# q and k copied in bank order, two log-decay matmuls per head, squares added on VectorE before the column sums

## The diff under test

Transposed q and k go to banks 2, 3, 4, 5 in the order in which they are made; the first pair's scores wait for two copies instead of four, and ScalarE copies v behind q and k instead of ahead of them. The two matmuls with `negtri` for a head become one over 384 columns, with the `negones` matmul behind it. The four squared tiles of a group are added to one on VectorE (two additions), and the column sums take two matmuls instead of eight, behind the first half of the projection. The semaphore `sq_added` replaces `sqs_ready`.

```diff
@@ -754,11 +754,11 @@
 
             pe.wait_ge(S["qk_normed"], 2)
             pe.wait_ge(S["K_evac"], 8)
-            for n in (0, 2, 1, 3):
+            for i, n in enumerate((0, 2, 1, 3)):
                 for m in range(2):
                     for a in range(2):
                         c0 = 512 * (n // 2) + 128 * (2 * (n % 2) + m)
-                        last = nc.tensor.transpose(ps[2 + n][:, 256 * m + 128 * a:256 * m + 128 * a + 128],
+                        last = nc.tensor.transpose(ps[2 + i][:, 256 * m + 128 * a:256 * m + 128 * a + 128],
                                                    qk[:, a, c0:c0 + 128], ident[:, :])
                 last.then_inc(S["qkT_done"], 1)
 
...
@@ -779,9 +779,8 @@
             def add_logs(h):
                 z, Lm = ps[2 + h % 4], attL[h % 2]
                 pe.wait_ge(S["L_ready"], h + 1)
-                mm(z[:, 0:256], negtri[:, :], Lm[:, 0:256], False, False, skip_group_check=True)
-                mm(z[:, 128:256], negones[:, :], Lm[:, 256:384], False, False, skip_group_check=True)
-                mm(z[:, 256:384], negtri[:, :], Lm[:, 256:384], False, True, skip_group_check=True).then_inc(S["zi_done"], 1)
+                mm(z[:, 0:384], negtri[:, :], Lm[:, 0:384], False, False, skip_group_check=True)
+                mm(z[:, 128:256], negones[:, :], Lm[:, 256:384], False, True, skip_group_check=True).then_inc(S["zi_done"], 1)
 
             def values_of_pair(m):
 
...
@@ -820,8 +819,9 @@
                     if n == 3:
                         last.then_inc(S["y5_done"], 1)
 
+            pe.wait_ge(S["qkT_act"], 2)
+            scores_of_pair(0)
             pe.wait_ge(S["qkT_act"], 4)
-            scores_of_pair(0)
             scores_of_pair(1)
             project_v(1, range(0, 4))
             pe.wait_ge(S["ones_ready"], 1)
...
@@ -841,12 +841,12 @@
             values_of_pair(3)
             s5_output_pair(3)
 
-            def sums_of_squares(sq, col, m):
+            def sums_of_squares(sq, col, added):
+                pe.wait_ge(S["sq_added"], added)
                 for a in range(2):
-                    last = mm(ps[7][:, col + a:col + a + 1], sq[:, m, 128 * a:128 * a + 128], ones_col, m == 0 and a == 0, m == 3 and a == 1,
+                    last = mm(ps[7][:, col + a:col + a + 1], sq[:, 0, 128 * a:128 * a + 128], ones_col, a == 0, a == 1,
                               skip_group_check=True)
-                if m == 3:
-                    last.then_inc(S["sso_done"], 1)
+                last.then_inc(S["sso_done"], 1)
 
             pe.wait_ge(S["pv_act"], 4)
             pe.wait_ge(S["wo_in"], 16)
...
@@ -856,9 +856,9 @@
                     for k in range(4):
                         last = mm(ps[2 + 2 * a + hf][:, :], mixT[:, 4 + k, 128 * a:128 * a + 128],
                                   w_out[:, 4 + k, 512 * hf:512 * hf + 512], k == 0, k == 3)
-                        if a == 0 and hf == 0:
-                            sums_of_squares(sqa, 2, k)
                     last.then_inc(S["opa_done"], 1)
+                    if a == 0 and hf == 0:
+                        sums_of_squares(sqa, 2, 1)
 
             project_attention(0)
 
...
@@ -879,7 +879,6 @@
                 last.then_inc(S["zg_done"], 1)
             project_attention(1)
 
-            pe.wait_ge(S["sqs_ready"], 4)
             pe.wait_ge(S["ys_ready"], 4)
 
             def project_state(a, hf):
...
@@ -889,9 +888,9 @@
                 for k in range(4):
                     last = mm(ps[n][:, :], mixT[:, k, 128 * a:128 * a + 128],
                               w_out[:, k, 512 * hf:512 * hf + 512], k == 0, k == 3)
-                    if a == 0 and hf == 0:
-                        sums_of_squares(sqs, 0, k)
                 last.then_inc(S["ops_done"], 1)
+                if a == 0 and hf == 0:
+                    sums_of_squares(sqs, 0, 2)
 
             def turn_h(a):
 
...
@@ -1242,12 +1241,12 @@
                          ps[2 + 2 * half][32 * m:32 * m + H, :].rearrange("p (n x) -> p n x", n=4)).then_inc(S["K_evac"], 1)
 
             act.wait_ge(S["gq_ready"], 1)
-            evac_v(0)
             for i, n in enumerate((0, 2, 1, 3)):
                 act.wait_ge(S["qkT_done"], i + 1)
                 t, g = ((qT, gq), (kT, gk))[n // 2]
                 m = 2 * (n % 2)
-                copy(t[:, m:m + 2, :], ps[2 + n][:, :].rearrange("p (m t) -> p m t", m=2), scale=g).then_inc(S["qkT_act"], 1)
+                copy(t[:, m:m + 2, :], ps[2 + i][:, :].rearrange("p (m t) -> p m t", m=2), scale=g).then_inc(S["qkT_act"], 1)
+            evac_v(0)
 
             def exp_log(h):
                 act.wait_ge(S["zc_ready"], h + 1)
...
@@ -1633,6 +1632,13 @@
                     scan_piece(2 * h - 2)
                     scan_piece(2 * h - 1)
 
+            def add_squares(sq):
+                both = sq.rearrange("p (n m) t -> p n m t", n=2)
+                step(tt(both[:, 0], both[:, 0], both[:, 1], ALU.add))
+                tt(sq[:, 0, :], sq[:, 0, :], sq[:, 1, :], ALU.add).then_inc(S["sq_added"], 1)
+
+            dve.wait_ge(S["pv_act"], 4)
+            add_squares(sqa)
             dve.wait_ge(S["sso_done"], 1)
             step(nc.vector.tensor_copy(sso[:, 2:4], ps[7][:, 2:4]))
             y = rsqrt_of_mean(sso[:, 2:4], 2, DS)
...
@@ -1657,9 +1663,11 @@
                 last = tt(mixT[:, m, :], mixT[:, m, :], sigt[:, m, :], ALU.mult)
             step(last)
             for m in range(4):
-                tt(sqs[:, m, :], mixT[:, m, :], mixT[:, m, :], ALU.mult).then_inc(S["sqs_ready"], 1)
+                last = tt(sqs[:, m, :], mixT[:, m, :], mixT[:, m, :], ALU.mult)
+            step(last)
             for m in range(4):
                 ts(mixT[:, m, :], mixT[:, m, :], g_os[:, m:m + 1], ALU.mult).then_inc(S["ys_ready"], 1)
+            add_squares(sqs)
             add_attention(1)
             dve.wait_ge(S["sso_done"], 2)
             nc.vector.tensor_copy(sso[:, 0:2], ps[7][:, 0:2]).then_inc(S["sso_evac"], 1)
```

More of the change, by code:

```diff
@@ L286, in build @@
         z_done zc_ready e_ready ln_ready sp_ready L_ready zi_done w_ready wm_ready pv_done pv_act
-        y5_done y5_gelu  yT_done yT_act yT_dve zg_done sig_ready sqs_ready ys_ready sso_done sso_evac
+        y5_done y5_gelu  yT_done yT_act yT_dve zg_done sig_ready sq_added ys_ready sso_done sso_evac
         opa_done oa_added ops_done h_ready h_part ssh_ready rsh_ready hs_ready hT_done hT_act hT_dve p1_ready rest_ready p2_ready parts_ready lg_done scores_ready mask_ready pos_done slots_ready pgT_done pgT_evac selx_ready
```

## What the kernel has to compute

```python
hn = rms_norm(h, g_mix);  u, q, k, v = split(hn @ w_in)
y_ssm = s5_mixer(u, ...)                     # diagonal SSM, gelu, GLU
q = rms_norm(q per head, g_q);  k = rms_norm(k per head, g_k)
# per head, strictly causal (mask: s < t):
z = q @ k.T / sqrt(64)
log_1m = where(mask, log_sigmoid(-z), 0)
after = reverse_cumsum(log_1m) - log_1m
w = where(mask, exp(log_sigmoid(z) + after), 0);  y_att = w @ v
h = h + concat(rms_norm(y_ssm, g_out_ssm), rms_norm(y_att, g_out_att)) @ w_out
h = h + moe_ffn(rms_norm(h, g_ffn), ...)     # 64 experts of width 256, top 8, one shared
```

## The kernel as it stood

| what | value |
|---|---|
| time, median of 3 runs | 622.24 us (620.83 to 623.54) |
| span of the profiled execution | 618.7 us (its own time was not recorded apart from the span) |
| PE busy | 580.8 us, 94% |
| DVE busy | 251.8 us, 41% |
| ACT busy | 133.6 us, 22% |
| DMA moved | 224.96 MB, mean 364 GB/s |
| chain that ended last | PE 82%, DMA 12%, DVE 2%, ACT 1% |

### Its profile

The page is one execution under the profiler, slowest core; times in us unless marked ns, Lnnn a source line. Parts: engine busy times, 40 slices in busy tenths (PEclk is TensorE's granted clock), DMA queues, the critical chain, the costliest instruction groups (busy, mean ns, idle before and its releaser), DMA issues.

```text
span 618.7 us, 9894 instructions
## 1 busy us (share of the span) xinstructions
PE 580.8 (94%) x3954; PEld 264.4 (43%) x3954; DVE 251.8 (41%) x674; ACT 133.6 (22%) x288; POOL 17.8 (3%) x48
## 2 busy tenths in 40 slices
PE   4999989999999998999889999999999999999775
PEld 1455456655543434434333434343443434344321
DVE  7999981447741334123222331322231413323122
ACT  3342763213321101102111202020211212110101
POOL 6000021000000000000000000000000000000000
PEclk9999999999999999999999999999999999999899
DMA  8944465993499999999999999999999999999993
GB/s 346 435 156 157 78 168 228 426 391 137 135 359 425 431 420 389 432 430 422 426 423 426 426 425 419 427 423 429 421 430 419 430 421 430 418 430 425 425 400 106
DMA packets 27676, 224.96 MB, mean 364 GB/s; under 512 B 6496, under 2 KB 6496, under 8 KB 9824
## 3 DMA queue, kind: packets, MB, share of 16 engines
q1 hardware_dynamic: 27456, 224.09, 88.6%
q10 hardware_dynamic: 176, 0.26, 0.1%
HBM read 222.11 MB, written 1.05 MB: 361 GB/s over the span
## 4 chain that ended last, share of the span: by engine, by line
PE 82%; DMA 12%; DVE 2%; ACT 1%; issue 1%; SPq 0%; POOL 0%; DVEq 0%; ACTq 0%
PE bank L678 79%; DMA ring<-in_e_w 6%; DMA wreg<-in_e_w 5%; PE bank L1060 1%; DMA wreg<-in_w_in 1%; DVE wreg L1411 1%; ACT reg_c L1186 0%; PE bank L1087 0%; PE bank L716 0%; PE bank L901 0%; ACT wreg L1186 0%; SPq L384 0%; DVE ring L1411 0%; DVE ring L1591 0%; DVE wreg L1701 0%
## 5 line engine op out<-in xcount | busy, mean ns | idle before, releaser
L678 PE MATMUL bank<-ring,wreg 128*32 128x512 f32 (+1 forms) x1264 | 249.7, 597 | 5.6 <-DMA wreg<-in_e_w 3.1
L678 PE MATMUL bank<-wreg 128*32 128x512 f32 (+4 forms) x441 | 145.1, 591 | 0.5 <-DMA ring<-in_e_w 0.4
L678 PEld LDWEIGHTS bank<-ring,wreg 128*32 128x32 f32 (+1 forms) x1264 | 71.3, 119 | 112.1 <-issue 111.1
L1411 DVE TENSOR_TENSOR wreg<-wreg,bank 128x256 f32<-128x256 f32 x28 | 11.8, 422 | 168.5 <-ACT wreg L1338 168.5
L678 PE MATMUL bank<-wreg,reg_ab 128*128 128x512 f32 (+1 forms) x192 | 76.6, 546 | 0.0
L678 PE MATMUL bank<-reg_ab,wreg 128*64 128x512 f32 (+2 forms) x192 | 70.8, 559 | 0.9 <-DVE reg_ab L1651 0.9
L678 PE MATMUL bank<-reg_d 128*128 128x512 f32 x136 | 63.2, 604 | 2.9 <-DVE reg_d L1850 2.9
L678 PE MATMUL bank<-side,wreg 128*32 128x512 f32 (+1 forms) x146 | 59.0, 601 | 3.3 <-DMA ring<-in_e_w 3.3
L1411 DVE TENSOR_TENSOR acc<-acc,bank 128x512 f32<-128x512 f32 x68 | 46.8, 689 | 29.8 <-PE bank L678 28.7
L1186 ACT ACTIVATE reg_d<-bank 128x512 f32<-128x512 f32 (+1 forms) x46 | 22.0, 479 | 161.4 <-PE bank L678 97.8
L678 PEld LDWEIGHTS bank<-wreg 128*32 128x32 f32 (+4 forms) x441 | 38.8, 123 | 37.5 <-issue 36.4
(11 more groups left out here) (193 smaller groups left out, 378.8 us busy)
## 6 DMA issues: line engine op xcount, KB each, us to landing
ring<-in_e_w SPq DMA_DIRECT2D x37, 2048.0 KB, 21.7
ring<-in_e_w SPq DMA_DIRECT2D x48, 1024.0 KB, 22.3
wreg<-in_e_w SPq DMA_DIRECT2D x14, 2048.0 KB, 22.0
reg_ab<-in_e_w SPq DMA_DIRECT2D x8, 2048.0 KB, 21.4
wreg<-in_e_w SPq DMA_DIRECT2D x12, 1024.0 KB, 15.3
side<-in_e_w SPq DMA_DIRECT2D x9, 1024.0 KB, 17.6
wreg<-in_w_in SPq DMA_DIRECT2D x3, 2048.0 KB, 22.9
wreg<-in_w_out SPq DMA_DIRECT2D x1, 4096.0 KB, 13.9
```

The costliest lines, as they stand in the source:

```text
L678: return nc.tensor.matmul(out_, lhsT, rhs, start=start, stop=stop, **kw)
L1411: return nc.vector.tensor_tensor(out_, a, b, op)
```

## Expected

One chain, mostly TensorE, was taken to set the time ahead of the expert stream. Copies 0, log decays 0.35 and column sums 2.65 make 3.0 us off 622.24, giving 619.3 us, 8 in 10 between 617.0 and 621.3.

## Timing with the edit

The kernel now needs 0.52% less time.

| | before | after |
|---|---|---|
| time, median of 4 runs | 621.95 us (620.83 to 623.54) | 618.45 us (617.94 to 618.64) |
| span of the profiled execution | 618.7 us | 616.8 us (its own time: 618.64 us) |
| PE busy, instructions | 580.8 us, 3954 | 578.9 us, 3914 |
| DVE busy, instructions | 251.8 us, 674 | 254.7 us, 678 |

The ratio is 0.9948, with a 95% interval of 0.9934 to 0.9962: 3.2 us less, between 2.4 and 4.1. The forecast was 619.3 us.

The account below looks back on a forecast made before the run.

Parts of the forecast that it names:

- Column sums: Sums among the projection matmuls: three of four pairs go in two groups, 0.44 us a pair, 2.65 us gained.
- Copies of q and k: Attention scores start about 1.4 us earlier, but VectorE's clamp starts only when the scan's addition ends: gain 0.
- Log decays: One of a head's three matmuls goes, columns stay 512, each costs about 0.07 us besides its columns: 0.35 us gained.
- The factor of five heads: Log decays: eight heads would give 0.57 us, but TensorE leads the chain in about five, so 0.35 us.
- The way to the end: Microseconds saved ahead of the expert stream should move the DMA-saturated stream and the end almost whole.
- The rival: Expert stream: TensorE's gain in front comes back as waits for weights, time stays at 622.2 us; no separate chance given.
- The sum: Whole kernel: 0 + 0.35 + 2.65 = 3.0 us gained, 0.5% of 622.24 us.

## Afterwards

### Why the prediction was right, and the step that missed

The kernel got faster by 3.2 us (ratio 0.9948, 0.9934 to 0.9962), and the main cause is that TensorE no longer issues twelve of sixteen one-column matmuls, the column sums of the squared tiles. They stood on the chain that sets the end, two groups of eight; each pair took 0.45 us of TensorE's time, and three of four pairs went in each group.

**Column sums: right.** The prediction gave 2.65 us to them, from the 1.30 us that a projection matmul with its pair took against 0.86 without. In the traces the stretch of projection matmuls with the first group fell from 5.24 to 3.90 us and that with the second from 12.00 to 10.66, 2.68 us together. With this part alone, in the kernel before, the time fell from 621.66 to 618.22 us (2.4 to 4.4 us by the interval). With the remaining sums issued four times over in the changed kernel, the additions on VectorE and the new place kept, it rose back by 2.6 us. The VectorE additions were expected to be covered by the projection matmuls: they were done 2.6 and 4.8 us before they were needed.

**Copies of q and k: right, 0.** The prediction said that the scores would come 1.4 us earlier and that nobody would take them, since VectorE's clamp waits behind the scan's addition. From VectorE's reduction over q and k to its clamp of the first scores it was 13.41 us before and 13.43 after, although the first pair's scores start 11.16 us behind the reduction before and 9.75 after. When the reader is free, not when the writer is done, is what to look at: the clamp's row before has no idle time of VectorE ahead of it. With VectorE's order turned, so that the clamps come ahead of the scan's products, VectorE does idle for the scores, 3.3 us with the new copies and 3.5 with the old.

**Log decays: missed.** The step that failed is "so each costs about 0.07 us besides": each of a head's three log-decay matmuls was taken to cost 0.07 us on top of its columns, which gave 0.35 us for one fewer in about five heads. Measured are 0.04 us, for all eight heads and the new copies together, from the q and k reduction to the output projection (40.15 us before, 40.11 after), and 1.07 us a head with two matmuls, 1.08 with three, 1.09 with four of the same 512 columns. What stands on top of the 0.86 us of columns, some 0.2 us, comes once for the group. The prediction divided it by the number of matmuls, with no row in which that number varied. The factor of five heads had no row behind it either, but did no harm: with four matmuls a head in place of two, 0.02 us more a head, the output projection comes 0.12 us later, so most heads do count. The Trainium skill, "TensorE: Matmul & The Clock Gate", Part 2 step ⑤ (NX overlap), has the drain of one matmul overlap the next, so that a stream costs its columns alone. By that rule, the number of matmuls is nearly free, and the traces agree at 0.01 us for one more, for matmuls of 128 to 384 columns. For the one-column sums they don't: a pair takes 0.45 us.

**The way to the end: right.** From VectorE's reduction over q and k to the second group of transposes of the residual, behind both projections, it is 82.87 us before and 80.15 after, 2.72 less, and from there to the end the traces take 618.7 - 143.36 = 475.3 us before and 616.8 - 141.60 = 475.2 after. So in these two the whole of it arrived. The same last stretch takes 474.3 to 476.9 us over the traces of all eight kernels, so one pair of traces is good to a microsecond or two only; the timed runs say the same more firmly, 3.2 us less with an interval from 2.4 to 4.1. The rival had the gain come back as waits for weights in the expert stream. These two rows, from the page of the kernel after (line, engine, out<-in, count | busy, mean ns | idle before), say that it did not:

```profile
L678 PE MATMUL bank<-ring,wreg 128*32 128x512 f32 (+1 forms) x1264 | 249.7, 597 | 5.6 <-DMA wreg<-in_e_w 3.1
L678 PE MATMUL bank<-side,wreg 128*32 128x512 f32 (+1 forms) x146 | 59.0, 601 | 3.3 <-DMA ring<-in_e_w 3.3
```

The idle times, 5.6 and 3.3 us, are to a tenth those of the page before.

**The size.** The sum was 3.0 us; the traces hold 2.7, the timed runs 3.2 with 2.4 to 4.1. The log decays were 0.3 us too many, so it is in part luck that the sum lies so near the timed 3.2. Whether the timed runs hold something over 2.7 us is not settled: with the copies and log decays changed and the sums left alone the kernel took 620.79 against 621.66 us (0.2 to 1.3 us less by the interval), of which its trace shows 0.03. That the copies and log decays are worth nearly nothing is thus shown by the traces, not by the times.

### What to carry to other kernels

A one-column matmul is far from free: a pair cost 0.45 us here, about half of a 512-column float32 matmul (0.86 us). When partial sums can be added on an engine that idles at that moment, take them off TensorE, and check that the additions end before TensorE comes by. Splitting or merging matmuls of 128 columns or more over the same columns moved 0.01 us a matmul, so price a merged matmul by its columns. An operand that comes earlier is worth something only if its reader's row shows idle time ahead of it that the operand ends.

### What the runs showed of the hardware

A pair of one-column column sums (four instructions, each with 128 weight columns) takes 0.45 us of TensorE, 0.11 us an instruction, at the full granted clock (1.00 in that stretch). With the sums issued four times over, 15 weight loads in a row fill 1.75 of the 1.84 us that the 16 instructions take, so the loads alone take nearly as long as the sums. The Trainium skill, "TensorE: Matmul & The Clock Gate", Part 2 step ① (LDWEIGHTS), says that the time of a weight load scales with the number of weight columns. All sums here have 128 weight columns, and no run varied that number, so this is not tested.

Not expected: the profiled executions differ by up to a microsecond in code that is the same in all of them, and that microsecond arises among VectorE's small instructions between 9.5 and 12.6 us. Most of these take 0.17 us, some far longer. In the kernel before the timeline has

```profile
7.23 4.55 POOL L632 COPY reg_ab<-reg_d 128x256 f32<-128x256 f32 x8 [1.58 <-DVE reg_d L1414]
...
9.72 0.53 DVE L1414 TENSOR_SCALAR ring<-ring 128x16 f32<-128x16 f32 x1
...
11.67 0.25 DVE L1471 RECIPROCAL ring<-ring 128x16 f32<-128x16 f32 x1
```

and in the kernel after

```profile
7.22 4.46 POOL L632 COPY reg_ab<-reg_d 128x256 f32<-128x256 f32 x8 [1.59 <-DVE reg_d L1413]
...
10.11 1.60 DVE L1413 TENSOR_SCALAR ring<-ring 128x16 f32<-128x16 f32 x1
...
12.62 0.25 DVE L1470 RECIPROCAL ring<-ring 128x16 f32<-128x16 f32 x1
```

The same instruction took 1.12 us in the kernel with only the sums changed, 1.62 with only the copies and log decays changed and with the sums issued four times over, and 0.62 with the log decays in four matmuls. In these six executions the reciprocal starts between 11.67 and 12.64 us, and the q and k reduction follows it after 48.82 or 48.83 us in all six, so what is lost there is carried on whole. GpSimd's eight copies end at 11.68 to 11.78 us in all of them, and the slow instructions all begin before that (the one of 1.60 us ends at 11.71, those behind it take 0.17 again). That points to GpSimd's copies holding VectorE up, but no run moved the copies, so it is not shown. Two traces are to be compared from a landmark behind such a place, not from their start.
